# A retrieval layer on eight cores: four v tiles loaded whole, u eight tiles ahead, and the look-up work of the first half in another place

**Profile.** One profiled execution on the slowest core, in us unless ns is written; L12 is line 12 of the kernel. 1 busy time (PEld: TensorE's weight loads), 2 busy tenths in 40 slices (PEclk: granted clock), 3 DMA queues, 4 the chain that ended last, 5 costly groups with the idle time before them and its releaser, 6 DMA issues. The chain is left out here.

```text
span 413.9 us, 4440 instructions; the slowest of 8 cores (404.9 to 413.9 us)
## 1 busy us (share of the span) xinstructions
PE 304.1 (73%) x1607; PEld 116.8 (28%) x1607; DVE 186.3 (45%) x518; ACT 72.3 (17%) x196; POOL 74.6 (18%) x93
## 2 busy tenths in 40 slices
PE   4979699999999776555561456758879767865655
PEld 1435374336322212222140322213223212221101
DVE  2270332420002202918607889999888544452001
ACT  3220222211002000010021122324333212221000
POOL 2000200000003000000720021213466423332000
PEclk9989788886788776775556555555897555555676
DMA  7999999999999999999999939658999999999994
GB/s 197 314 333 348 336 342 351 339 346 337 342 340 326 336 353 340 336 332 348 331 325 343 321 114 292 230 183 275 313 340 341 341 347 342 343 341 298 344 340 160
DMA packets 16606, 129.98 MB, mean 314 GB/s; under 512 B 2464, under 2 KB 3104, under 8 KB 5540
## 3 DMA queue, kind: packets, MB, share of 16 engines
q1 hardware_dynamic: 7208, 66.48, 47.6%
q0 software_dynamic: 9376, 63.22, 45.5%
HBM read 133.32 MB, written 0.26 MB: 323 GB/s over the span
## 5 line engine op out<-in xcount | busy, mean ns | idle before, releaser
L779 DVE CUSTOM_DVE_ANT_0 sq<-ring,psum 128x1024 f32<-128x1024 f32 x64 | 75.6, 1218 | 32.0 <-DMA ring<-in_peer_u,idx 29.1
L1106 PE MATMUL psum<-xt,ht 96*128 96x512 bf16 x128 | 59.0, 565 | 32.0 <-DVE dot L779 27.0
L1127 PE MATMUL psum<-ring,ht 128*32 128x512 f32 x248 | 50.1, 892 | 14.9 <-DMA ring<-in_peer_v,idx_v 14.6
L383 POOL DMA_INDIRECT ring<-in_peer_u,idx x32 | 30.2, 944 | 93.0 <-DVE idx L742 60.8
L380 POOL DMA_INDIRECT ring<-in_peer_v,idx_v x31 | 30.9, 996 | 80.7 <-DVE idx_v L718 28.9
L815 PE MATMUL psum<-ring,xt 128*32 128x256 f32 x256 | 27.6, 598 | 17.9 <-DMA ring<-in_w_pq 14.3
L952 PE MATMUL psum<-ring,ht 128*128 128x512 f32 x64 | 39.8, 754 | 0.0
L1106 PEld LDWEIGHTS psum<-xt,ht 96*128 96x128 bf16 x128 | 8.7, 109 | 84.0 <-DVE dot L779 73.4
L481 ACT ACTIVATE dot_act<-dot 128x1 f32<-128x1 f32 x32 | 9.4, 295 | 95.0 <-DVE dot L779 88.1
L837 PE MATMUL psum<-ring,ht 128*128 128x320 f32 x64 | 24.9, 518 | 0.0
L815 PE MATMUL psum<-ring,ht 128*32 128x128 f32 (+1 forms) x256 | 19.6, 384 | 4.4 <-DMA ring<-in_w_lat 4.3
(11 more groups left out here) (234 smaller groups left out, 301.4 us busy)
## 6 DMA issues: line engine op xcount, KB each, us to landing
ring<-in_w_z SPq DMA_DIRECT2D x8, 2048.0 KB, 31.6
ring<-in_w_out SPq DMA_DIRECT2D x8, 2048.0 KB, 13.9
ring<-in_w_pq SPq DMA_DIRECT2D x8, 2048.0 KB, 35.5
ring<-in_w_lat SPq DMA_DIRECT2D x8, 832.0 KB, 18.4
ring<-in_w_uq SPq DMA_DIRECT2D x4, 768.0 KB, 26.5
xt<-in_xt SPq DMA_DIRECT2D x4, 512.0 KB, 12.5
ring<-in_w_ukv SPq DMA_DIRECT2D x2, 1024.0 KB, 26.1
ht<-in_subkeys SPq DMA_DIRECT2D x1, 1024.0 KB, 21.3
```

The costliest lines, as they stand in the source:

```text
L383: G.indirect_dma_start(ring[:, (G0 + g) % SLOTS, :], None, d["peer_u"], bass.IndirectOffsetOnAxis(idx[:, half, pair:pair + 1], 0)).then_in ...
L779: V.tensor_tensor_reduce(junk[:, cs], ring[:, use % SLOTS, cs], psum[:, 4 + 2 * a:6 + 2 * a, :].rearrange("p b n -> p (b n)"), 1.0, 0.0, A ...
L1106: ins = MM(bank[4 + j], pick_row[0:PARTS * T, n % PAIRS].rearrange("p a n -> p (a n)"), x_rows[0:PARTS * T, QC * j:QC * (j + 1)], start=Tr ...
L1127: ins = MM(psum[T * j:T * (j + 1), 2, :], coefs[:, n, :], w[:, :, j, :], start=n == 0, stop=n == TILES - 2)
```

**Old kernel.**

| | us |
|---|---|
| median of 3 runs | 417.51 (416.39 to 417.78) |
| profiled execution, its time | 415.73 |
| its span, slowest core (core 1) | 413.9 |
| spans of cores 0 to 3 | 413.0 to 413.9 |
| spans of cores 4 to 7 | 404.9 to 409.5 |
| PE busy | 304.1 (73%) |
| DVE busy | 186.3 (45%) |
| ACT busy | 72.3 (17%) |
| POOL busy | 74.6 (18%) |
| moved by the DMA engines | 129.98 MB, mean 314 GB/s |

**Task.**

```python
def retrieve(xblk):                       # x: tokens after RMSNorm
    q = (xblk @ w_q).reshape(t, HEADS, 2, D_HALF)
    s = einsum('thpd,hpnd->thpn', q, subkeys)          # 8 heads, 2 x 128 keys
    sv, si = top_k(s, 16)
    cand = sv[:, :, 0, :, None] + sv[:, :, 1, None, :] # 16 x 16 pairs
    top_s, top_pos = top_k(cand, 16)
    experts = ...                                      # 16 of 16384 per head and token
    g = softmax(top_s)
    a = gelu(einsum('thkd,td->thk', u_tab[experts], xblk))
    return einsum('thk,thkd->td', g * a, v_tab[experts])
```

**Modification.** Four things are done. (1) u runs 8 tiles ahead of its v (LAG 12 becomes 8), and the v of tiles 0 to 3 (FULL) is gathered by `idx` of half 0, all 128 rows, without a look-up; `place_block(0)` then takes each tile's own code for the code found. (2) On TensorE `tabulate(0)` moves from before the last query tile to behind `key_scores(1)`, and ACT's copies for it (`keep_turned(0)`) move behind the copy of the second half's scores. (3) `spread_gates(1)` gets a bank of its own and stands at the loop's head, VectorE's part of it behind the merge of the tables; `spread_coefficients(1)` is the first to wait for it. (4) `look_up(0)` and `look(0)` go away; looks 1 to 3 are made in turns 0 to 2 and looks 4 to 7 in turns 9 to 12 (LATE_LOOKS), with block 1's list in turn 2 and block 2's in turn 12.

```diff
-LAG = 12
+LAG = 8
+FULL = 4
+GATE_BANKS = [4, 1]
+LATE_LOOKS = {n: n + 1 for n in range(GROUP - 1)} | {n: n - 5 for n in range(9, 9 + GROUP)}
...
                 if what == "u":
                     pool.wait_ge(S["idx_ready"], half + 1)
+                elif tile < FULL:
+                    pool.wait_ge(S["idx_ready"], 1)
                 else:
...
-                elif what == "v":
+                elif what == "v" and tile >= FULL:
...
-                    G.indirect_dma_start(ring[:, (G0 + g) % SLOTS, :], None, d["peer_u"],
+                    G.indirect_dma_start(ring[:, (G0 + g) % SLOTS, :], None, d["peer_" + what],
                                          bass.IndirectOffsetOnAxis(idx[:, half, pair:pair + 1], 0)).then_inc(rows_in[g % SLOTS], 16)
...
+            def keep_turned(half):
+
+                for g in range(half * GROUP, (half + 1) * GROUP):
+                    act.wait_ge(S["turned_mm"], g + 1)
+                    A(turned_i[:, GROUP * g:GROUP * (g + 1), :].rearrange("p g n -> p (g n)"), bank[(7, 2)[g % 2]], ACT.Copy).then_inc(S["turned_out"], 1)
+                act.wait_ge(S["table_mm"], half + 1)
+                A((table, table1)[half], bank[5 + half][:, 0:NKEYS], ACT.Copy).then_inc(S["table_out"], 1)
...
                 A(sc[:, :, :].rearrange("p a n -> p (a n)"), bank[3][:, 2 * P:4 * P], ACT.Copy).then_inc(S["sc_out"], 1)
+                if half:
+                    keep_turned(0)
                 act.wait_ge(S["top_sub"], half + 1)
                 A(gate[:, :], gate[:, :], ACT.Exp, accum_out=gsum[:, 0:1]).then_inc(S["gate_exp"], 1)
...
+            keep_turned(1)
...
-                dve.wait_ge(S["look_mm"], g + 1)
+                dve.wait_ge(S["look_mm"], g)
...
-                step(V.tensor_scalar(found[:, 0, ns], code[:, ns].bitcast(U32), 16, None, ALU.logical_shift_right))
-                step(V.tensor_scalar(found[:, 1, ns], found[:, 0, ns], 3 << 7, None, ALU.bitwise_and))
-                step(V.copy_predicated(found[:, 0, ns], found[:, 1, ns], own_bits[:, 1, ns]))
+                if b == 0:
+                    step(V.tensor_copy(found[:, 0, ns], own_bits[:, 1, ns]))
+                else:
...
+                if half == 0:
+                    keep_gates(0)
...
+            place_block(0)
             dve.wait_ge(S["table_out"], HALVES)
             V.copy_predicated(table, table1.bitcast(mybir.dt.uint16), table1).then_inc(S["table_ready"], 1)
-            look(0)
-            place_block(0)
+            keep_gates(1)
...
-                if n < 2 * GROUP - 1:
-                    look(n + 1)
+                if n in LATE_LOOKS:
+                    look(LATE_LOOKS[n])
                 if n == GROUP - 2:
                     place_block(1)
-                if n == 2 * GROUP - 2:
+                if n == max(LATE_LOOKS):
                     place_block(2)
...
                 if n == N_Q // 2 + 6:
-                    tabulate(0)
                     spread_gates(0)
             turn_retrieval(1)
             key_scores(1)
+            tabulate(0)
             spread_picks(1)
             tabulate(1)
-            spread_gates(1)
...
-            look_up(0)
+            spread_gates(1)
+            pe.wait_ge(S["turned_out"], HALVES * GROUP)
+            pe.wait_ge(S["table_out"], HALVES)
             for n in range(TILES):
                 spread_tokens(n)
-                if n < 2 * GROUP - 1:
-                    look_up(n + 1)
+                if n in LATE_LOOKS:
+                    look_up(LATE_LOOKS[n])
```

More of the change, by code:

```diff
@@ L706, in look @@
                 ins.then_inc(S["looked"], 1)
-                dve.wait_ge(S["looked"], g + 1)
+                dve.wait_ge(S["looked"], g)
             def place_block(b):
@@ L712, in place_block @@
                 width = ns.stop - ns.start
-                step(V.tensor_scalar(found[:, 0, ns], code[:, ns].bitcast(U32), 16, None, ALU.logical_shift_right))
-                step(V.tensor_scalar(found[:, 1, ns], found[:, 0, ns], 3 << 7, None, ALU.bitwise_and))
-                step(V.copy_predicated(found[:, 0, ns], found[:, 1, ns], own_bits[:, 1, ns]))
+                if b == 0:
+                    step(V.tensor_copy(found[:, 0, ns], own_bits[:, 1, ns]))
+                else:
+                    step(V.tensor_scalar(found[:, 0, ns], code[:, ns].bitcast(U32), 16, None, ALU.logical_shift_right))
+                    step(V.tensor_scalar(found[:, 1, ns], found[:, 0, ns], 3 << 7, None, ALU.bitwise_and))
+                    step(V.copy_predicated(found[:, 0, ns], found[:, 1, ns], own_bits[:, 1, ns]))
                 step(V.tensor_tensor(place[:, 0, ns], found[:, 0, ns], own_code[:, ns], ALU.not_equal))
@@ L732, in _, with keep_gates @@
             step(V.tensor_scalar(own_bits[:, 0, :], own_bits[:, 1, :], 16, None, ALU.logical_shift_left))
+            def keep_gates(half):
+                dve.wait_ge(S["gates_mm"], half + 1)
+                V.tensor_copy(gates[:, half, :], bank[GATE_BANKS[half]][:, 0:PAIRS]).then_inc(S["gates_set"], 1)
+                dve.wait_ge(S["gates_set"], half + 1)
+                a = PATTERNS["window"].start + T - 2
+                V.tensor_tensor(token_gates[:, half * PAIRS:(half + 1) * PAIRS, :], over(gates[:, half, :], 2), repeat(patterns[:, a:a + 2], PAIRS),
+                                ALU.mult).then_inc(S["token_gates_set"], 1)
             for half in range(HALVES):
@@ L748, in _ @@
                 V.tensor_tensor(picks[:, 1], repeat(gate[:, :], 2 * HH), over(pattern("head_of"), TOPK), ALU.mult).then_inc(S["gates_ready"], 1)
[L749 to L752, removed]
-                V.tensor_tensor(token_gates[:, half * PAIRS:(half + 1) * PAIRS, :], over(gates[:, half, :], 2), repeat(patterns[:, a:a + 2], PAIRS),
-                                ALU.mult).then_inc(S["token_gates_set"], 1)
+                if half == 0:
+                    keep_gates(0)
             def mark_places(n):
@@ L1039, in spread_gates @@
                     pe.wait_ge(S["gates_set"], half)
-                MM(bank[4][:, 0:PAIRS], picks[:, 1].rearrange("p a k -> p (a k)"), pattern("pair_of"),
+                MM(bank[GATE_BANKS[half]][:, 0:PAIRS], picks[:, 1].rearrange("p a k -> p (a k)"), pattern("pair_of"),
                    start=True, stop=True).then_inc(S["gates_mm"], 1)
@@ L1069, in look_up @@
             def look_up(g):
-                if g == 0:
+                if g == 1:
                     pe.wait_ge(S["table_ready"], 1)
-                    pe.wait_ge(S["turned_out"], HALVES * GROUP)
                 else:
-                    pe.wait_ge(S["looked"], g)
+                    pe.wait_ge(S["looked"], g - 1)
                 for a in range(GROUP):
@@ L1110, in _ @@
             pe.wait_ge(S["x_rows_set"], 1)
-            pe.wait_ge(S["gates_set"], HALVES)
+            pe.wait_ge(S["gates_set"], 1)
             def spread_coefficients(n):
+                if n == 1:
+                    pe.wait_ge(S["gates_set"], HALVES)
                 pe.wait_ge(S["shares_ready"], n + 1)
```

**Outcome.** New time over old: 0.9713, so faster.

The changed kernel takes **404.55 us** (median; 402.81 to 406.15) where the kernel before takes 416.39 (415.33 to 417.98), both on one chip: ratio **0.9713**, 95% interval 0.9691 to 0.9735. The forecast was 405 on a scale where before stood at 417.5; 0.9713 of that is 405.5. The profiled execution took 404.38 us with a span of 402.5 on core 1, against 413.9 before.

The account below looks back on a forecast made before the run. DMA transfers bound the kernel, with a hole from 230 to 300 us: -19.9 + 2.7 + 4.5 = -12.7 us takes the profiled 415.7 to 403.0, 405 on the median's scale (400 to 408); overall range 399 to 412.

Parts of the forecast that it names:

- The hole and the full queue: Core 1, 230 to 300 us: 6.8 MB not moved, 19.9 us of missing transfer, not made up later; the change closes it.
- Last query tile at 207.73, retrieval 7.5 us earlier: TensorE, core 1: without tabulate(0) ahead, tile and second retrieval move 7.5 us earlier; 3.4 if the pause stays.
- Table under VectorE's search: Second half's search: tabulate(0), some 3.4 us, 7 with a pause, fits under the 9.8 us VectorE needs anyway.
- Front shortened by 2.8 us: Merged table to first dot: about 1.1 us replace 3.94, with look-up 0 and the gates off the front.
- First dot at 232.2: Core 1: the first dot moves from 242.53 to 232.2, by 7.5 us of retrieval and 2.8 of front.
- what would show it: Signs listed beforehand; right: no 10 us stretch from 230 to 250 under 320 GB/s; wrong: a gap after v3 and u11.
- Thin queue, 4.5 us (0 to 9): From 247 to about 275 us, one or two gathers queued, DMA 17% under 340 GB/s: costs 4.5 us, bounds 0 and 9.
- v in full, 0.93 MB, 2.7 us: Gather queue: loading v tiles 0 to 3 whole adds 0.93 MB, 2.7 us; bounds 1.4 and 5.
- The loop holds: Later turns: 4.56 us a turn against 5.6 to 5.8 for two gathers, so the queue deepens until transfers bound again.
- the retrieval gains less: Rival for the query phase: the pause stays, 3.4 us gained, first dot at 236.3; 409 to 412 us, chance 0.23.
- rival of a gain spent: Rival for the stretch after the first dot: slow single gathers use up the gain; 413 to 418 us, chance 0.06.
- the slower rival: Rival for the loop from v4 on: the queue never deepens, stream stays at 283 GB/s; 419 to 428 us, chance 0.05.

Follow-up runs that it names:

- the held kernel: The changed kernel with GpSimd holding its gathers from the seventh on until the last query tile is used; ratio 0.9648 to the kernel before.
- the held kernel with the table first: The held kernel with the first half's table, tabulate(0), put back ahead of the last query tile; ratio 0.9652 to the kernel before.

**Why the prediction was right, and where it was not.**

The total came within 1 us. Step by step:

- **The hole and the full queue.** Right: 19.9 us missing before, and queue and bytes set the end; with the byte price measured, a hole closed is time gained.
- **Last query tile at 207.73, retrieval 7.5 us earlier.** This step failed. The tile started at 207.14, but was done only 3.2 us earlier, and the scores were read 1.94 us earlier, below even the other bound of 3.4. The prediction read the pause as part of tabulate(0)'s time on core 1 and took the larger of its two bounds, "the slowest core's own row". The runs show a pause that stays with the gathers and strikes what runs beside them, 8.1 us of earlier start becoming 3.2 of earlier end. Of the 1.29 us between 3.23 and 1.94, the clock explains 0.55: without the table's products ahead it is granted at 0.50 (214 to 217), and turn and key scores take 0.69 and 1.08 us; before, at 0.84 (217 to 220), 0.49 and 0.73. Most of the rest lies between the last key score and ScalarE's copy of it, 0.86 us where it was 0.07; no run says why. The row that spoke against my choice was shown: idle time without a releaser, and a core 4 that needed half the time.
- **Table under VectorE's search.** Right: from the scores to the merge 18.70 us pass, before and after.
- **Front shortened by 2.8 us.** Right: merge to first dot 1.30 instead of 3.94, 2.64 us.
- **First dot at 232.2.** So it came at 237.95 on core 1, 5.75 us late, and v4 went out at 251.49; the forecast had its first data at 247.4 already. Of "what would show it", 338 GB/s from 230 to 240 holds; 301 from 240 to 250 and 196 from 250 to 260 don't, and of the signs of being wrong the gap after v3 and u11 came.
- **Thin queue, 4.5 us (0 to 9).** Mis-sized the other way. Core 4 had its first dot at 232.91, near enough the forecast, and missed 1.4 us in all from 230 to 300. With one gather a turn the queue loses less than the stretch 280 to 290 of the earlier trace rows made me think.
- **v in full, 0.93 MB, 2.7 us.** Right: 0.97 MB, 2.9 us.
- **The loop holds.** Right: 338 to 343 GB/s from 270 to 300, 335 to 360.

So the right total is partly luck, two errors against each other: the late dot made the hole on core 1 6.9 us, where core 4 with its dot in time misses 1.4, and the forecast had written down 4.5. Had only the thin queue been sized rightly, the forecast would have been 402; the held kernel, whose first dot is about in time, measures 0.9648 x 417.5 = 402.8.

Of the rivals, "the retrieval gains less" is what happened, with its mechanism (the pause stays) and about its first dot (236.3; 237.95 came). Its price of 4 us on top of the thin queue's 4.5 would be 8.5 us of hole; 6.9 came. The rival of a gain spent fell, as single gathers paid less than was taken, not more, and the slower rival fell: the queue deepened from 270 on. The Trainium skill, "DMA: Bandwidth & Descriptors", section "Anatomy of one DMA — SWDGE (gpsimd) path", counts about 2 us per DMA beside the bytes. The trace does not show that cost added up here: on core 4 the DMA engines move 312 to 328 GB/s from 240 to 270 us with few gathers ahead, which is 3.2 to 3.4 us for a full tile of 1.05 MB.

What is shown: the pause is in both kernels, in full on cores of one die only, and it comes while gathers are issued one behind the other; holding them from the seventh on until the last query tile is used keeps it off that tile and gains 5.9 us in the kernel before and 2.7 to 3.4 in the changed one. What stops the engines is not shown by any row here and stays open, and so do the exact condition and why one die has it and the other not. The changed kernel's trace speaks against two near causes: VectorE runs nothing on core 1 for all but the last half microsecond of GpSimd's gap, and on cores 0 to 3 no packet of the instruction queues (q8, q14) falls between 204 and 217 us.

**What to carry to other kernels.**

An idle time that no releaser ends need not belong to the instruction that stands there: compare the same place on the other cores before you credit it to that work, and take the smaller gain if they lack it. A prefetch that goes out in one burst can hold up what runs beside it; issue what the queue needs to stay full and hold the rest until the critical stretch is over. And work moved off TensorE's path may have been what kept its clock up: count the slower products behind it.

**What was not expected of the hardware.**

- While ten to fourteen gathers of 1 MB were issued every 1.2 us by all eight cores, there was a stretch on three or four cores of one die in which TensorE went on in pieces, GpSimd issued nothing for 3.68 us, and VectorE took up the gates, whose product had ended at 207.2, only at 212.71. Which die it is stayed the same on each of three chips, over 11 or 12 executions of the kernel before, and was not the same on all three. With six in one go it did not come in this phase, with eight only in a lesser form on three cores; the next eight after the six had it again, on one die.
- Products ahead of a short critical stretch gave back half of their own time: in the held kernel with the table first, the last tile's products ran in 1.07 to 1.18 us, without it in 1.94 on seven cores and 1.52 on one; of the 2.9 us by which core 1 started later, 1.4 were left at the scores.
